# Each weight piece fetched by two transfers of half its columns

## What was changed

The load issues two transfers for a piece, each for half of its columns, and both raise the semaphore of the slot. The readers wait for twice the count, that is for both halves.

```diff
+PARTS = 2
...
         def piece_landed(eng, piece):
             n = PLACE[piece]
-            eng.wait_ge(landed[n % SLOTS], 16 * (n // SLOTS + 1))
+            eng.wait_ge(landed[n % SLOTS], 16 * PARTS * (n // SLOTS + 1))
             return ring[:, n % SLOTS, :]
...
-                sp.dma_start(ring[:, n % SLOTS, 0:src.shape[1]], src).then_inc(landed[n % SLOTS], 16)
+                part = src.shape[1] // PARTS
+                for at in range(0, src.shape[1], part):
+                    sp.dma_start(ring[:, n % SLOTS, at:at + part], src[:, at:at + part]).then_inc(landed[n % SLOTS], 16)
```

## What the kernel has to compute

```python
mod = jax.nn.silu(c) @ w_mod[l] + b_mod[l]                  # 2048 x 12288
sh1, sc1, g1, sh2, sc2, g2 = jnp.split(mod[:, None, :], N_MOD, axis=-1)
h = rms_norm(x, pre_mix_norm[l]) * (1.0 + sc1) + sh1
proj = h @ w_in[l]                                          # 2048 x 9728
q_a, k_a, v_a, f_b, q_b, i_b, g_b, gate_a, gate_b = jnp.split(proj, split_idx, axis=-1)
y_a = sliding_window_sink_attention(q_a, k_a, v_a, attn_sinks[l]) @ w_branch_a[l]
o_b = hgrn2_chunkwise(q_b, f_b, i_b, lb)
y_b = hgrn2_output(o_b, g_b, hg_out_norm[l], h.dtype) @ w_branch_b[l]
merged = jax.nn.sigmoid(gate_a) * y_a + jax.nn.sigmoid(gate_b) * y_b
x = x + g1 * rms_norm(merged @ w_out[l], post_mix_norm[l])
h = rms_norm(x, pre_ffn_norm[l]) * (1.0 + sc2) + sh2
y = conv_ffn(h, w_ffn_up[l], ffn_conv_w[l], ffn_conv_b[l], w_ffn_down[l])   # d_ff 5504
x = x + g2 * rms_norm(y, post_ffn_norm[l])
```

## Where the time went without the edit

| | |
|---|---|
| time, median of 3 runs | 1156.35 us (1151.11 to 1186.76) |
| profiled execution: time, span of the slowest core | 1120.31 us, 1118.5 us |
| spans of the 8 cores | 1112.0 to 1118.5 us |
| busy share: TensorE matmul, VectorE, ScalarE | 86%, 55%, 29% |
| DMA queue of the weights | 26439 packets, 355.73 MB, 93.0% of 16 engines' span |
| mean granted clock of TensorE, slowest core | 0.922 |

### One profiled run, no edit

The page is one execution under the profiler, slowest core; times in us unless marked ns, Lnnn a source line. Parts: engine busy times, 40 slices in busy tenths (PEclk is TensorE's granted clock), DMA queues, the critical chain, the costliest instruction groups (busy, mean ns, idle before and its releaser), DMA issues.

```text
span 1118.5 us, 25572 instructions; the slowest of 8 cores (1112.0 to 1118.5 us)
## 1 busy us (share of the span) xinstructions
PE 963.9 (86%) x11598; PEld 818.9 (73%) x11598; DVE 616.2 (55%) x992; ACT 324.4 (29%) x493; POOL 0.6 (0%) x8
## 2 busy tenths in 40 slices
PE   1298879799999999898889989799998888979886
PEld 0255556699645558888788988699998777979886
DVE  4876653577676772324211200467656555579887
ACT  4000011020234433022200000044443433368765
POOL 0000000000000000000000000000000000000000
PEclk9598889799999999999999999899999999868888
DMA  9989898979998999999999799799999999999993
GB/s 287 310 295 326 289 311 301 327 257 342 331 344 283 336 332 339 343 341 345 341 329 332 261 325 329 243 312 337 344 345 344 345 335 333 348 347 341 349 346 151
DMA packets 26547, 357.36 MB, mean 319 GB/s; under 512 B 3011, under 2 KB 3267, under 8 KB 3717
## 3 DMA queue, kind: packets, MB, share of 16 engines
q1 hardware_dynamic: 26439, 355.73, 93.0%
HBM read 355.19 MB, written 0.52 MB: 318 GB/s over the span
## 4 chain that ended last, share of the span: by engine, by line
PE 46%; DMA 37%; DVE 11%; issue 4%; ACT 2%; SPq 0%; DVEq 0%; ACTq 0%
PE bank L393 18%; DMA weight_ring<-w_mod 13%; DMA weight_ring<-w_up 12%; PE bank L541 7%; DMA weight_ring<-w_down 6%; DMA weight_ring<-w_in 6%; PE bank L485 5%; DVE mod_acc L729 5%; PE bank L635 5%; PE bank L661 3%; DVE w_split L1010 3%; ACT w_split L1272 2%; PE bank L462 1%; PE bank L416 1%; PE bank L647 1%
## 5 line engine op out<-in xcount | busy, mean ns | idle before, releaser
L729 DVE SCALAR_TENSOR_TENSOR mod_acc<-weight_ring,c_silu,mod_acc 128x512 f32<-128x512 f32 x352 | 237.1, 745 | 75.5 <-DMA weight_ring<-w_mod 75.4
L1010 DVE TENSOR_TENSOR w_split<-weight_ring,w_split 128x1024 fp32r<-128x1024 f32 x172 | 205.2, 1222 | 114.5 <-ACT w_split L1272 113.0
L393 PE MATMUL bank<-region_x,weight_ring 128*64 128x100 f32 x4608 | 215.6, 255 | 36.1 <-issue 20.6
L393 PEld LDWEIGHTS bank<-region_x,weight_ring 128*64 128x64 f32 x4608 | 208.5, 141 | 42.5 <-issue 33.6
L1272 ACT CAST w_split<-weight_ring 128x1024 fp32r<-128x1024 f32 x172 | 177.3, 1047 | 128.5 <-DMA weight_ring<-w_up 99.4
L661 PE MATMUL bank<-region_v,weight_ring 128*64 128x100 f32 x2752 | 131.6, 254 | 8.5 <-DMA weight_ring<-w_up 5.5
L661 PEld LDWEIGHTS bank<-region_v,weight_ring 128*64 128x64 f32 x2752 | 123.1, 139 | 15.1 <-DMA weight_ring<-w_up 8.2
L635 PE MATMUL bank<-w_split,act_pair 128*128 128x256 f32 x688 | 112.2, 320 | 15.8 <-DVE w_split L1010 15.8
L635 PEld LDWEIGHTS bank<-w_split,act_pair 128*128 128x128 f32 x688 | 100.2, 224 | 23.7 <-DVE w_split L1010 16.6
L541 PE MATMUL bank<-region_x,weight_ring 128*128 128x512 f32 x256 | 111.7, 594 | 0.0
L635 PE MATMUL bank<-w_split,h_pair 128*128 128x256 f32 x688 | 94.0, 290 | 0.0
(11 more groups left out here) (167 smaller groups left out, 642.6 us busy)
## 6 DMA issues: line engine op xcount, KB each, us to landing
weight_ring<-w_mod SPq DMA_DIRECT2D x48, 2048.0 KB, 18.5
weight_ring<-w_up SPq DMA_DIRECT2D x43, 2048.0 KB, 25.2
weight_ring<-w_in SPq DMA_DIRECT2D x32, 2048.0 KB, 22.8
weight_ring<-w_down SPq DMA_DIRECT2D x21, 2048.0 KB, 23.4
weight_ring<-w_out SPq DMA_DIRECT2D x8, 2048.0 KB, 10.2
weight_ring<-w_in_half SPq DMA_DIRECT2D x12, 1024.0 KB, 13.1
weight_ring<-w_a SPq DMA_DIRECT2D x4, 2048.0 KB, 13.3
weight_ring<-w_b SPq DMA_DIRECT2D x4, 2048.0 KB, 9.4
```

The lines of the kernel that those rows point to most:

```text
L393: i = mm(b[r:r + P // 2, at * WIN:(at + 1) * WIN], w[:, kt, n * P + r:n * P + r + P // 2], src(kt), start=kt == 0, stop=kt == kts - 1)
L729: STT(dst, src, c_silu[:, kt:kt + 1], dst, ALU.mult, ALU.add).then_inc(mod_steps, 1)
L1010: TTe(part[:, :, P:2 * P], w, part[:, :, 0:P].bitcast(F32), ALU.subtract).then_inc(split_lo, 1)
```

## Timing with the edit

Over 21 executions each, the median went from 1152.72 us to 1156.70 us (1152.76 to 1161.27), 4.0 us or 0.35% more. Of the kernel before, three of the 21 lie at 1126 to 1140 us, with the profiled one at 1120 us, and the other 18 at 1146 to 1192 us. The mean of those four, 1131 us, is what the ratio fits as its base, so this ratio sets its fastest executions against the ordinary ones of the changed kernel. Which of the two numbers belongs to the change is what the experiments had to settle.

What follows compares the result with a forecast made beforehand. The prediction took the kernel to be bound by weight streaming where the change acts. With issues at 0 and packets at 3 us, 1156 + 3 gave 1159 us, range 1140 to 1184.

Steps and rivals of the forecast that it cites:

- Within 2%: Whole kernel: a time within 2% of the one before, chance 0.73; faster by over 2% 0.08, slower by over 2% 0.19.
- The issues, which were held to cost nothing: SyncE's queue: 173 added issues of 0.33 to 0.43 us, some 57 to 74 us, hidden; term 0, at most 0.4 us.
- No penalty of the smaller rows beyond some 2%: DMA queue: rows of 16 KB become 8 KB; 353 GB/s for each busy unit in 280 to 360 us, against 340 and 346.
- 2% of 414 us of DMA in the chain, 8 us, of which 3 us were taken: DMA's part of the chain of waits: a 2% packet penalty would be 8 us; the forecast took 3 us.
- The strongest way to end slower, a fall to 321 GB/s and 1187 us: Full-rate stretches: fixed packet and transfer time unhidden, 346 to 321 GB/s, some 31 us; slower by over 2% had chance 0.19.

## Review

### Why the prediction was right in its number, and what it got wrong

**Main cause of the measured outcome.** Halving the columns turns packets of 16 KB into packets of 8 KB, and this lowers the rate of a full queue by 2 to 2.5% (from 345 to 347 GB/s down to 336 to 338 in the first pair of profiles, and with both kernels on one chip from 337 to 341 down to 331 to 333). One transfer with 8 KB packets gave the same rate as two (333 to 337 and 334 to 337 GB/s, on a chip on which the kernel before has no profile), so it is the packets and not the number of transfers. With half of the value-projection and forget-gate matmuls left out of both kernels the queue sets the pace nearly everywhere, and the lower rate costs 7.5 us between the medians and 10.4 us between the median spans of single cores. In the whole kernel TensorE covers most of it: 1.4 and 3.9 us between the median spans of the cores below 1140 us, on two chips (the second from four executions of the changed kernel), and a ratio of 0.9987 (0.9939 to 1.0034) that can't be told from no change. The 2% of the first ratio, 1.0225, are not the change: they are the TensorE clock. It was 0.78 to 0.81 in place of 0.99 to 1.00 between 225 and 395 us on six of eight cores of the profiled execution, which lengthened the value projections and forget gates on core 0 by 32.6 us, while a core with full clock in the same execution ended at 1115.0 us. In that first series every one of the 21 executions of the changed kernel had such cores: 116 of 168 ended above 1140 us, with a mean clock of 0.91 over their span at the median, and 44 below 1130 us, with 0.95. Of the kernel before, cores were recorded there for the profiled execution alone; that its four fastest executions were free of the low clock and the other 18 not is argued from the level of the times.

**The number.** A time of 1159 us was forecast, 3 us more than the 1156 us known then; 1156.70 us was measured, 4.0 us more than the 1152.72 us of the longer series. Within 2% was held to be likeliest, and the later series bears it out. That the time itself came within 3 us is in part luck: the measured 1156.70 us contain a low TensorE clock (32.6 us on core 0 of the profiled execution), the 1156 us started from very likely do too, since the kernel before had just been profiled at 1120 us, and the prediction has no term for it. On another chip the same changed kernel took 1139.36 us.

**The issues, which were held to cost nothing.** Right as far as can be seen, but not for the stated price. An issue was taken as 0.33 to 0.43 us; split, the issues for `w_mod` took 0.45 to 0.50 us at the median and up to 3.2 us. The chain of waits gives SyncE's queue 1 to 2% of the span with two transfers for a piece, where it gave 0%, so the issues aren't quite off the path. One transfer with 8 KB packets ended no earlier than two, so the second issue adds no time that shows. With four transfers the median reached 1.05 us, the issues were 19% of the chain, and the time rose by more than the lower rate explains, so the margin is small.

**No penalty of the smaller rows beyond some 2%.** Nearly right in size, from a reading that doesn't carry it: the rate fell by 2.5% in the first pair of profiles, and about 2% with both kernels on one chip. It was read from the stretch 280 to 360 us, whose 321 GB/s at a share of 0.91 was scaled to 353. But only 1 MB in 5 moved in 8 KB rows there, and a rate divided by a share under 1.00 isn't the rate of a full queue: 353 lies above the 346 that the full queue reached. The stretches of a full queue were the ones to compare, and they needed a run with small packets beside them. The 13 pieces of half size, whose rows fall from 8 to 4 KB, were left out of the count too: packets under 8 KB rose from 3717 to 9813, and 3328 of these are such rows.

**2% of 414 us of DMA in the chain, 8 us, of which 3 us were taken.** The 3 us fit what the whole kernels show (1.4 and 3.9 us by single cores), and the 8 us are near the 7.5 to 10.4 us seen with TensorE out of the way, where DMA holds 47% of the chain and not 37%. But the cut from 8 to 3 us had no reason given. The runs give one: while TensorE is busy 100 of 100 us, the queue makes up a lower rate with a higher share (0.97 against 0.94).

**The strongest way to end slower, a fall to 321 GB/s and 1187 us.** Right in kind and too large: the fall ended at 336 to 338 GB/s. Even 4 KB packets kept 324 to 328 GB/s, at 1176.64 us.

**What was missing.** TensorE's clock was in the rows (0.81 near the end) and got no term, though it moves a core by some 30 us where TensorE sets the pace, eight times the 4.0 us between the medians. The width of the range came from the spread of the three timed executions (1151 to 1187 us), all of them well above the profiled one at 1120 us, without asking what set them apart.

### What to carry to other kernels

Before a small difference is put down to a change, compare the cores of one execution: if some of them end at the old time with the new code, the rest is something else. Give a lower DMA rate its price only in the stretches where the queue is full, since elsewhere it is paid out of the queue's idle share. Keep rows long and all 128 partitions in each transfer: halving the rows cost 2 to 2.5% of the rate, halving them again another 2.4%, and halving the partitions of each transfer a third of it.

### What the runs showed of the hardware

- Two transfers of 64 partitions each, with whole 16 KB rows, moved 223 GB/s where transfers of 128 partitions with 8 KB rows moved 335, and the kernel took 1579.62 us in place of 1139.36. The row length mattered far less than how many partitions one transfer writes.
- The Trainium skill, page "DMA: Bandwidth & Descriptors", "Rules for kernel authors", gives 128 partitions and at least 1 MiB for each DMA as the condition of the highest bandwidth. The halves here are of that size and still lose 2%; by these traces the length of each row counts too. An estimate from the rates of a full queue (346 to 337.5 GB/s from 16 to 8 KB, and on another chip 335 to 327 GB/s from 8 to 4 KB) is 10 to 19 ns on an engine for each added packet.
- The granted clock of TensorE differed between pairs of cores: in one execution it was 0.79 to 0.81 on cores 0 to 5 and 1.00 on cores 6 and 7 from 300 to 400 us, all with TensorE busy throughout. In the kernel before, all eight cores had 1.00 in that stretch with TensorE busy throughout. In another execution of the changed kernel a similar low value fell in another stretch (0.83 on cores 2 and 3 from 480 to 600 us), where the queue was full at 330 to 332 GB/s on all eight cores, so it cost nothing that shows in the rate.
- With the weights split into four transfers a piece, one issue on SyncE took 1.05 us at the median and up to 4.7 us, against 0.33 us unsplit, while the queue was full.
